# Output projection's pieces multiplied inside the scan's last pair, and gate and norm rows made by TensorE

### What does this kernel compute?

```python
mix_l = matmul(concatenate([ya_l, yb_l, yc_l], -1), w_out)         # 2048 x 2048
xl = layer_norm(ALPHA * xl + g1 * mix_l, ln1_g, ln1_b)
h = xl * (1.0 + sc2) + sh2
xl = layer_norm(ALPHA * xl + g2 * matmul(square(relu(matmul(h, w_up))), w_down),
                ln2_g, ln2_b)                                       # w_up 2048 x 8192, w_down 8192 x 2048
# g1, sh2, sc2, g2: four of six slices of silu(c) @ ada_w + ada_b
def wkv_scan(...):                                                  # 12 heads, both directions
    s = s * w_t + (s @ a_t) b_t^T + v_t k_t^T ; y_t = s @ r_t
```

### What does the change do?

Pieces 0 to 9 of `w_out` (gMLP's and attention's) are multiplied inside the last pair: nine behind given products of the first stage, the tenth in the groups. Five more go between every other chain step, one stands behind the chain. Their sums take banks 4 and 5 there, so the last pair's other products rotate over banks 0 to 3 and 7. Pieces 0 to 3 are loaded already in pair 2; the ring's slots are reordered (`slot2`) so that pieces 15 to 24 go where pieces 0 to 9 were, and SyncE's queue issues 14 to 24 ahead of the residual rows. The gate and norm rows no longer pass through DRAM: `row_spread` multiplies a column, repeated over 64 stationary columns, by the identity, and ScalarE copies the result (`take_row`). In pair 1 the rows of `ada_w` are taken a little later.

```diff
+ROW_AFTER_FIRST = (14, 15, 16, 17)
+MIXED_EARLY = APAIRS + CPAIRS
+MIXED_AFTER = (3, 5, 7, 9, 11, 12, 13, 14, 16)
+FIRST_SLOTS = (0, 11, 12, 13, *range(1, 11), RING2)
+SLOTS_IN_TURN = (*FIRST_SLOTS[:MIXED_EARLY], *range(RING2 + 1, RING2 + FREED_EARLY), *FIRST_SLOTS[MIXED_EARLY:], *range(RING2 + FREED_EARLY, SLOTS2))
 def slot2(n):
-    if n < RING2 + FREED_EARLY:
-        return n
-    order = [*range(10), *range(RING2 + FREED_EARLY, SLOTS2), *range(10, RING2 + FREED_EARLY)]
-    return order[(n - RING2 - FREED_EARLY) % SLOTS2]
+    return FIRST_SLOTS[n] if n < len(FIRST_SLOTS) else SLOTS_IN_TURN[(n - len(FIRST_SLOTS)) % SLOTS2]
+SPREADS, SPREAD_FROM = 6, (None, 0, 1, None, 2, 3)
...
+        if j + 1 == BPAIRS:
+            rotating = cycle((0, 1, 2, 3, 7))
+            for b in range(2):
+                add(("wo", b), 4 + b, "v")
...
                     if j == 2:
                         scatter(last)
+                        features_stored(sp)
+                        for n in range(4):
+                            piece2(n)
                 elif j == last:
...
                     sp.wait_ge(R["rows"], ROWS_WHOLE)
-                    for n in range(ROWS_FROM + RINGW):
-                        piece2(n)
-                    features_stored(sp)
-                    for n in range(ROWS_FROM + RINGW, RING2):
+                    for n in range(4, RING2):
                         piece2(n)
             load_late(last)
+            for n in range(RING2, RING2 + 1 + MIXED_EARLY):
+                piece2(n)
             ready(sp, ("inv", last, 2), ("gk", last, 2), ("rr", last, 0))
             there(sp, ("at", last, 2))
             there(sp, ("bk", last, 4))
             sp.dma_start(xr, xtok).then_inc(E["x"], 16)
-            over_halves(lng, lnrows[0], E["rows"])
-            over_halves(lnb, lnrows[1], E["rows"])
             there(sp, ("zz", last, 2))
             there(sp, ("w", last, 2))
-            sp.wait_ge(F["gates"], 32)
-            gate_row(grow1, 0, E["gate1"])
-            gate_row(grow2, 1, E["gate2"])
-            sp.dma_start(lncol, small_lncol).then_inc(E["rows"], 16)
-            for n in range(RING2, N2):
+            sp.dma_start(lncol, small_lncol).then_inc(E["columns"], 16)
+            for n in range(RING2 + 1 + MIXED_EARLY, N2):
                 piece2(n)
-                if n == PLACE2["up", 4, 0]:
-                    sp.wait_ge(E["normed"], 4)
-                    for a, x in ((lng, 2), (lnb, 3)):
-                        over_halves(a, lnrows[x], E["ln2"])
...
+            def row_spread(x):
+                if x % 3:
+                    pe.wait_ge(E["columns"], 16)
+                for b in range(2):
+                    key = ("sp", x, b)
+                    bank = fill(key)
+                    for h, hs in enumerate(heads):
+                        for i in range(4):
+                            k = 8 * b + 4 * h + i
+                            column = lncol[:, KT * SPREAD_FROM[x] + k:KT * SPREAD_FROM[x] + k + 1] if x % 3 else modv[:, 2 + x, k, 0:1]
+                            mm = pe.matmul(bank[hs, P * i:P * i + P], column.to_broadcast([P, HD]), ident, start=True, stop=True)
+                    mm.then_inc(full(key), 1)
...
+                    if j == last and n in MIXED_AFTER:
+                        mixer_piece(MIXED_AFTER.index(n))
...
+                    if j == last and g == 0:
+                        mixer_piece(MIXED_EARLY - 1)
...
+            ready(pe, ("ms", 2), ("mt", ROWS_WHOLE // 4 - 1))
+            row_spread(0)
             for n, step in enumerate(CHAIN):
                 chain(last, *step)
-                mixer_piece(n)
+                if n % 2 == 0:
+                    mixer_piece(MIXED_EARLY + n // 2)
             read(last)
             mean(last)
             variance(last)
-            for n in range(len(CHAIN), KT):
+            for n in range(MIXED_EARLY + (len(CHAIN) + 1) // 2, KT):
                 mixer_piece(n)
...
             for e in range(EFF):
                 if e + 1 < EFF:
                     up(e + 1)
+                if 1 <= e < SPREADS:
+                    row_spread(e)
...
-            store_gate(0)
-            store_gate(1)
+            def take_row(x):
+                if x == 4:
+                    act.wait_ge(E["normed"], 4)
+                for b in range(2):
+                    take(("sp", x, b), (grow1, lng, lnb, grow2, lng, lnb)[x][:, 512 * b:512 * b + 512])
+            take_row(0)
```

More of the change, by code:

```diff
@@ L267, in bank_uses @@
     for b in range(2):
-        add(("wo", b), b, "v")
+        add(("sp", 0, b), 2 + b, "s")
     add(("st", 0), 4, "v")
@@ L274, in bank_uses @@
         add(("ft", e), 2 + e % 2, "s")
+        if 1 <= e < SPREADS:
+            for b in range(2):
+                add(("sp", e, b), 4 + b, "s")
     for b in range(2):
@@ L299, in build_block @@
 def build_block(nc, ada, adarows, adaquarters, wst, wq, wvu, wrg, w_out, w_up, w_down, tokens, xtok, small_both, small_first, small_par, small_taps,
-                small_cmask, small_amix, small_masks, small_lncol, bias, lnrows, loraw, lorab, out):
+                small_cmask, small_amix, small_masks, small_lncol, bias, loraw, lorab, out):
     with ExitStack() as es:
@@ L306, in build_block @@
         ximg, xtimg = (internal(n, (BPAIRS, BLOCKS, BASE * BASE)) for n in ("inverse_blocks", "turned_inverse_blocks"))
-        gates = internal("gate_rows", (2, KT, P))
         hatd = internal("scaled_decays", (BPAIRS, 2, P, IW))
@@ L451, in build_block @@
         xr, lng, lnb, grow1, grow2 = (f2(D // 2) for _ in range(5))
-        lncol = f2(2 * KT)
+        lncol = f2(4 * KT)
         U = f2(D // 2)
@@ L479, in build_block @@
                                                "late", "inner", "receptances", "scaled", "stored", "low_stored",
-                                               "steps", "lora_tanh", "gathered", "blocks", "solved", "images", "gates", "rates", "mixed", "norms")}
+                                               "steps", "lora_tanh", "gathered", "blocks", "solved", "images", "rates", "mixed", "norms")}
         R = {n: sem("scan_" + n) for n in ("masks", "late", "inverse", "zeroed", "steps", "entry", "own",
@@ L485, in build_block @@
         receptances_loaded = [sem(f"scan_receptances_{n}_loaded") for n in ("even", "odd")]
-        E = {n: sem("second_" + n) for n in ("gate1", "gate2", "rows", "x", "ln2", "steps", "summed", "local", "var", "std", "normed", "h", "final", "stored")}
+        E = {n: sem("second_" + n) for n in ("columns", "x", "steps", "summed", "local", "var", "std", "normed", "h", "final", "stored")}
         rawld2 = [sem(f"raw2_slot_{b}_loaded") for b in range(SLOTS2)]
@@ L1302, in _ @@
                         chain(j - 1, *CHAIN[n - CHAIN_FROM])
-                    if rows is not None and n in ROW_AFTER:
-                        row_piece(rows + ROW_AFTER.index(n))
-                    if rows is not None and n == ROWS_TURNED_AFTER:
+                    places = ROW_AFTER_FIRST if j == 1 else ROW_AFTER
+                    if j == last and n in MIXED_AFTER:
+                        mixer_piece(MIXED_AFTER.index(n))
+                    if rows is not None and n in places:
+                        row_piece(rows + places.index(n))
+                    if rows is not None and j > 1 and n == ROWS_TURNED_AFTER:
                         quarter_turned(rows // 4)
@@ L1318, in _ @@
                     if rows is not None:
-                        for i in ((4,), (5,), (6, 7))[g]:
+                        if j == 1 and g == 0:
+                            quarter_turned(rows // 4)
+                        for i in ((), (4, 5), (6, 7))[g] if j == 1 else ((4,), (5,), (6, 7))[g]:
                             row_piece(rows + i)
@@ L1659, in _ @@
                         decays(last)
-                    if with_rows and n + 1 == ROWS_TURNED_AFTER:
+                    if with_rows and j > 1 and n + 1 == ROWS_TURNED_AFTER:
                         quarter_summed(2 * j - 2)
+                if j == 1:
+                    quarter_summed(0)
                 if j:
@@ L1697, in _ @@
                     store_lower(last)
-            def store_gate(c):
-                act.dma_start(gates[c].rearrange("k p -> p k"), modv[:, 2 + 3 * c, :, 0], allow_slow_non_contiguous=True).then_inc(F["gates"], 16)
-            ready(act, ("ms", 2), ("mt", ROWS_WHOLE // 4 - 1))
-            store_gate(0)
-            store_gate(1)
+            def take_row(x):
+                if x == 4:
+                    act.wait_ge(E["normed"], 4)
+                for b in range(2):
+                    take(("sp", x, b), (grow1, lng, lnb, grow2, lng, lnb)[x][:, 512 * b:512 * b + 512])
+            take_row(0)
             read(last)
@@ L1728, in _ @@
                 squared(e)
+                if 2 <= e <= SPREADS:
+                    take_row(e - 1)
             std(1)
@@ L2147, in _ @@
                         chain(j - 1, *CHAIN[n - CHAIN_FROM])
```

(18 more changed lines are left out.)

### What does the profiler show before the change?

How to read it: one execution, slowest core, us unless ns; L and a number is a source line. 1 busy time by engine, 2 the same in 40 slices (tenths; PEclk the granted TensorE clock), 3 DMA queues, 4 the chain that set the end, 5 groups by cost and what they waited for, 6 DMA issues and landing times.

```text
span 1580.3 us, 25180 instructions; the slowest of 8 cores (1537.0 to 1580.3 us)
## 1 busy us (share of the span) xinstructions
PE 1270.7 (80%) x10811; PEld 870.5 (55%) x10811; DVE 609.7 (39%) x1044; ACT 307.4 (19%) x553; POOL 362.1 (23%) x436
## 2 busy tenths in 40 slices
PE   3677989999979999999986788987577666666665
PEld 0245788999759888888875566766222111111111
DVE  0224557455584267777784344343240000000001
ACT  0113400111441134322342313333000000000000
POOL 1100053232033006696776670000000000000000
PEclk9978777899989999999978878897689999899999
DMA  9997777665662132435256897669569999999996
GB/s 298 317 301 247 231 246 234 203 211 193 208 202 64 54 114 63 138 122 159 80 170 171 261 303 227 195 220 332 42 205 341 339 343 340 334 345 337 342 335 261
DMA packets 109134, 360.63 MB, mean 228 GB/s; under 512 B 46988, under 2 KB 50584, under 8 KB 80864
## 3 DMA queue, kind: packets, MB, share of 16 engines
q1 hardware_dynamic: 88744, 300.08, 58.8%
q10 hardware_dynamic: 20280, 58.95, 11.7%
HBM read 336.92 MB, written 22.07 MB: 227 GB/s over the span
## 4 chain that ended last, share of the span: by engine, by line
DMA 40%; PE 36%; POOL 12%; issue 6%; DVE 4%; SPq 1%; ACT 1%; ACTq 0%; DVEq 0%; POOLq 0%
DMA buf<-w_up 12%; DMA buf<-w_down 12%; DMA buf<-ada 6%; PE bank L897 6%; PE bank L898 6%; POOL buf L869 6%; PE bank L899 6%; POOL buf L868 5%; PE bank L1107 3%; DMA buf<-diagonal_blocks 2%; PE bank L1141 2%; DMA gate_rows<-buf 1%; PE bank L984 1%; PE bank L1115 1%; DMA buf<-adarows 1%
## 5 line engine op out<-in xcount | busy, mean ns | idle before, releaser
L1269 PE MATMUL bank<-buf 128*64 128x512 f32 x1152 | 285.2, 621 | 131.3 <-DMA buf<-w_down 66.1
L897 PE MATMUL bank<-buf 128*128 128x330 f32 (+1 forms) x832 | 300.4, 361 | 4.1 <-DVE buf L1775 2.6
L898 PE MATMUL bank<-buf 128*128 128x330 f32 (+1 forms) x832 | 293.6, 353 | 0.0
L899 PE MATMUL bank<-buf 128*128 128x330 f32 (+1 forms) x832 | 292.9, 352 | 0.0
L1269 PEld LDWEIGHTS bank<-buf 128*64 128x64 f32 x1152 | 73.4, 140 | 328.0 <-DMA buf<-w_down 118.0
L897 PEld LDWEIGHTS bank<-buf 128*128 128x128 f32 x832 | 165.4, 199 | 26.1 <-issue 12.6
L899 PEld LDWEIGHTS bank<-buf 128*128 128x128 f32 x832 | 165.2, 199 | 8.3
L898 PEld LDWEIGHTS bank<-buf 128*128 128x128 f32 x832 | 165.9, 199 | 7.0
L2196 DVE TENSOR_TENSOR buf<-bank,buf 128x512 f32<-128x512 f32 x4 | 2.8, 692 | 389.7 <-PE bank L1269 389.6
L846 POOL CAST buf<-buf 128x1024 fp32r<-128x1024 f32 x30 | 34.1, 1135 | 400.0 <-DMA buf<-wst 400.0
L869 POOL TENSOR_TENSOR buf<-buf 68x30 f32<-68x30 f32 (+9 forms) x180 | 121.6, 675 | 14.1
(11 more groups left out here) (239 smaller groups left out, 1406.3 us busy)
## 6 DMA issues: line engine op xcount, KB each, us to landing
buf<-w_up SPq DMA_DIRECT2D x64, 1024.0 KB, 32.6
buf<-w_down SPq DMA_DIRECT2D x64, 1024.0 KB, 32.9
buf<-ada SPq DMA_DIRECT2D x32, 1024.0 KB, 10.6
buf<-adaquarters SPq DMA_DIRECT2D x32, 1024.0 KB, 18.1
buf<-adarows ACTq DMA_DIRECT2D x60, 512.0 KB, 6.2
buf<-wst SPq DMA_DIRECT2D x52, 512.0 KB, 4.5
buf<-w_out SPq DMA_DIRECT2D x16, 1024.0 KB, 20.2
buf<-wvu SPq DMA_DIRECT2D x16, 512.0 KB, 5.0
```

Source lines behind the costliest of these rows:

```text
L897: pe.matmul(dst, wh[slot][:, c], high, start=k == 0, stop=False)
L898: pe.matmul(dst, wh[slot][:, c], rest, start=False, stop=False)
L899: mm = pe.matmul(dst, wl[slot][:, c], high, start=False, stop=k == KT - 1)
L1269: mm = pe.matmul(dst[hs, :], lhs, piece[:, columns(b, h)], start=first, stop=last_one)
```

### How fast was the old version?

| | us |
|---|---|
| median of the timed runs | 1574.07 |
| the profiled execution's own time | 1582.1 |
| its span on the slowest core (core 3) | 1580.3 |
| spans of the eight cores | 1537.0 to 1580.3 |
| TensorE busy | 1270.7 (80%) |
| VectorE / ScalarE / GpSimd busy | 609.7 / 307.4 / 362.1 |
| DMA mean rate | 228 GB/s |

### What was predicted before the run?

The weights' stream, once unbroken, was taken to set the end: 1172 + 108 x 3.18 + 10 us of tail = 1525 profiled, 55 us under 1580. Less 11 us, the gain is 44: 1574 - 44 = 1530 us, between 1508 and 1554.

### Faster or slower?

Run time went down by 3.6%.

The kernel after took 1517.91 us (median of four runs, 1513.27 to 1519.99), the kernel before 1576.59 us beside it: a ratio of 0.9637, 95% interval 0.959 to 0.9685, that is 57 us less by the ratio. The profiled core (the slowest, core 4) has a span of 1511.1 us, the others 1484.2 to 1506.4. Ratios leave out executions in which the cores of one die had a lower clock, and for two later kernels (gates alone, norms alone), whose chip gave cores 4 to 7 a lower clock with every kernel, the slowest of cores 0 to 3 is compared, in the executions that left these alone. The later kernels ran on four chips in all, so each is given as a ratio to the kernel before on its own chip.

The account below looks back on a forecast made before the run.

Parts of the forecast that it names:

- The stream of weights sets the end: From the scan's last pair on, 144 pieces of 1 MB stream through a ring; the end follows when it runs unbroken.
- the product's time: Start of the MLP: its first product was to come at about 1172 us, against 1182.5 before.
- 108 pieces: In the MLP: pieces still to come at its first product, with some 20 ahead in the ring, 3.18 us each.
- the tail: At the kernel's end, after the last pieces: 10 us added to the sum.
- Eleven pieces land in slots that the early products free: In the last pair: pieces 14 to 24 take slots freed by the ten early products and land by about 1128 us.
- Ten products lengthen the pair by 23 us: Last pair: ten pieces at about 2.3 us each add 23 us, the 17 us hole goes; it ends about 6 us later.
- 11 us off for instruction holes of a busier queue and for ring waits: Fetch holes in the pair and ring waits were to take 11 us off the 55 us gain, leaving 44.
- The norm rows' broadcasts make TensorE's 17 us hole: Late in the last pair: broadcasts starve TensorE's instructions, a 17.2 us hole that puts the gate rows' store at 1134 us.

Follow-up runs that it names:

- gates alone: The kernel before with only the two gates' rows made by TensorE, norm rows still broadcast from DRAM: 1524.2 us on the slowest of cores 0 to 3, ratio 0.969.
- norms alone: The kernel before with only the four norm rows made by TensorE, gates still stored and broadcast: 1561.1 us on the slowest of cores 0 to 3, ratio 0.993.

### Why was the prediction right in direction and size, and where its steps failed?

**The main cause: the gate rows' way through DRAM is gone.** With the gates' and norms' rows made by TensorE and nothing else changed, the kernel took 1526.3 us, 0.9664 of before (53 us less), where the full change took 0.9637 (57 us less). With the two gates' rows alone made so, the slowest of cores 0 to 3 went from 1572.2 to 1524.2 us, with the four norm rows alone to 1561.1, a difference that lies within the spread of these runs. Before, ScalarE stored 16 KB in 4-byte packets, and the load queue stood until they had landed.

**"The stream of weights sets the end": right where the stream breaks, and only half of it in the finished kernel.** Holding the loads of the finished kernel back until the end of the scan's chain, with TensorE's work unchanged and its first MLP product 5 us later on the median core (the finished kernel is the one with the whole change), brought it from 0.9637 to 0.9865 of before, 36 us. In the finished kernel stretches of 17 us and more average 333 to 369 GB/s from 1080 us on, where 75 and 2 GB/s flowed for 45 us. But there the ring is full when the MLP begins: with 9 us more of transposes ahead of the MLP the load queue waited up to 18.6 us for a slot, the rate fell to 3 GB/s, and the end moved by 7 us. From the MLP's first product to the end it was 345 to 351 us on all eight cores, whenever that product came. So in the finished kernel TensorE's way to that product sets the end as well. The prediction's sum was built so (the product's time, then 108 pieces, then the tail), though its opening sentence names the stream alone.

**"Eleven pieces land in slots that the early products free": true, and worth little once the rows are gone.** They were issued from 1080 us. But without early products, and with the rows made by TensorE, the loads went on at 1106 us anyway. The early products, loads and slots alone, with the rows through DRAM, gave 0.9895 (17 us); on top of the rows they gave 0.9664 to 0.9637, 4 us (8 by the medians), and the intervals overlap. The prediction put both halves in one sum and never asked what each would give alone.

**"Ten products lengthen the pair by 23 us": mis-sized.** From the first `tr` product of the last pair but one to the row product ahead of the last chain it is 55.4 us without them (1061.9 to 1117.3, rows by TensorE in both) and 63.7 us with them (1060.7 to 1124.3): 8 us. The prediction priced their own time, 23 us, as if it all came on top. Of the 21 us that they took (nine at 1.94 us, one at 3.68), 6.5 went into gaps that TensorE had in that stretch (idle 11.7 us, then 5.2), and 6.5 came back because the other products took less time there, at a granted clock of 0.89 instead of 0.82. The MLP's first product came at 1163.4 us, not 1172.

**"11 us off for instruction holes of a busier queue and for ring waits": the failed term.** No gap without a visible cause was over 3 us between the start of the last pair and the MLP, on any core, with the stream at 334 to 369 GB/s, and the wait for a free slot lowered the rate on the slowest core only for some 5 us (184 GB/s). Without that deduction the prediction's own sum is 1574 - 55 = 1519 us; measured were 1517.9. That they agree so closely is partly luck. In the profiled executions the sum gives 1525 us and the core took 1511: the first product came 8.6 us earlier than foreseen, and from it to the end it was 347.7 us, not 353.4. The profiled execution of the kernel before, from which the sum starts, was also 8 us above its median.

**"The norm rows' broadcasts make TensorE's 17 us hole": wrong cause.** Only two of the eight cores of the kernel before had a hole of that length. With these broadcasts kept and the gates made by TensorE there was no hole (no gap behind them over 3.4 us on any core) and 298 GB/s flowed on the core looked at; with them gone and the gates' store kept a hole of 9.1 us remained; with a store that nothing read but the load queue waited for, and no broadcast at all, one of 10.7 us. The row of 75 GB/s at a DMA share of 0.73 said it: engines that are busy and move little. The prediction put the hole down to the broadcasts; by these runs the slow stretch and the hole belong to the stores of the gates. Both came ahead of this core's own store (1134 us), which points to the stores of other cores; no run switched the store off on some cores alone. The slow stretch was missing from the sum as a term of its own.

How the loss splits: with the rows made by TensorE, a queue that merely stood until the chain's end gave back 0.9664 to 0.9857, 30 us; adding the store and waiting for its landing gave 0.994, 13 us more, with intervals that overlap; the last 0.006 (9 us) is left for the broadcasts. The first part is well shown. The split of the rest isn't settled. Moving the store out of the queue's way would have helped little: with nobody waiting, it slowed the stream to 241 GB/s for 109 us and the kernel took 0.9895 of before, where the same kernel without the store took 0.9664 (36 us, on another chip). Here a page bears on it: the Trainium skill, "DMA: Bandwidth & Descriptors", section Specifications, gives 512 B as the least transfer for full rate and says that below it the engines read, modify and write. The trace agrees as far as rates go (the 16 KB in 4-byte packets took 18.4 us to land on quiet engines); that this is the reason for the slow stretch is not shown by any run. Nor did any run store the gates in large packets, so that the fault lies in the packets' size, and not in a store as such, is argued and not shown.

### What carries over to other kernels?

When a stretch shows the DMA engines busy and few GB/s, look for small packets, on this core and on the others, before you blame the large transfer beside them: here sparing 4128 small packets of 0.02 MB in all gave far more than moving ten matrix products forward. A column that must become a row on all partitions was here better made by TensorE (16 small products, 32 instructions in the trace, 2.65 us) than sent through DRAM. When a stream through a ring no longer breaks, look whether the ring is full: then the engine that empties it sets the end. When a change has two halves that free the same resource, sum each alone: the second may only give again what the first has given.

### What did the runs show of the hardware that was not expected?

One core's small stores slow the other cores. Core 5 of the kernel before stored its gates at 1071 us of its own time; some 50 us later it only had weights to load, and its stretches and the DMA counts from 1126 to 1142 us read:

```profile
1104.00:1124.00 20.00, 12.09 (x44) 5.03 (x46) 10.73 (x19) 0.29 (x1) 0.00 (x0) 0.74 1.08 373
1124.00:1144.00 20.00, 8.08 (x32) 2.17 (x28) 0.00 (x0) 0.00 (x0) 0.00 (x0) 0.71 0.85 39
1144.00:1164.00 20.00, 15.57 (x56) 4.17 (x52) 0.00 (x0) 1.19 (x2) 0.00 (x0) 0.78 0.99 354
```

```profile
DMA packets 71, 0.56 MB, mean 35 GB/s; under 512 B 3, under 2 KB 3, under 8 KB 3
```

71 packets, all but three of 8 KB, at 35 GB/s: next to nothing of its own was small, and the rate fell to a tenth for 20 us. Stretches like it appear on most cores in the four kernels whose stores of gates are waited for, and on none in the other six (the finished kernel, held or with more transposes too; rows by TensorE with and without the standing queue; gates alone). In the kernel with the store that nobody waits for, three cores have short ones (8 us at 29 to 43 GB/s), and for the most part the slowness is spread out instead. Since the cores don't start together, the trace doesn't say whose stores meet when; that the stores of several cores must fall together is a guess.

The same store took 18.4 us to land on quiet engines and 122.9 us inside the stream. And TensorE is held up with it: in the kernels whose store is waited for, every hole without a visible cause of 9 us or more (the longest 17.5) stands in or just behind such a slow stretch, while at 340 GB/s of large packets there were none over 3 us behind the start of the last pair's groups in the finished kernel.
